# A token mixer in units of 256 tokens: stationary weights, attention in rounds of four heads, 256-wide taps

## The chip, the core and the metric

The kernel runs on one core of a Trainium2 chip. The metric is the device time of the whole launch in microseconds (us); lower is better. Engines: PE (TensorE, matmuls; PEld is its weight load), DVE (VectorE), ACT (ScalarE), POOL (GpSimd), SP (SyncE, which only issues DMAs here).

## What is computed

One layer over 2048 prompt tokens and 64 sample tokens of width 1024. Cut to what matters here:

```python
mod = silu(c) @ w_ada + b_ada; sh1, sc1, g1, sh2, sc2, g2 = split(mod, 6)
proj = (x * (1 + sc1) + sh1) @ w_in          # 1024 -> q 512, k 128, v 128, a 512, g 512
attn = attention(q, k, v)                    # 8 heads of 64, 2 kv heads; each 64-token chunk sees 192 keys
                                             # + relative bias, + one sink logit per head
u    = a * sigmoid(g); y = depthwise_conv(u, 31 taps) + b_dw; conv = silu(layer_norm(y))
x1   = layer_norm(ALPHA * x + (1 + g1) * (concat(attn, conv) @ w_out)) * ln1_g + ln1_b
h2   = x1 * (1 + sc2) + sh2
out  = layer_norm(ALPHA * x1 + (1 + g2) * hierarchical_moe(h2)) * ln2_g + ln2_b   # 4x4 experts, top 2
```

The outputs also hold the last keys, values and convolution inputs. Products with `w_in`, `w_out` and the expert weights are made as three fp16 matmuls (hi*hi, hi*lo, lo*hi), the rest in fp32.

## The kernel before, in words

`build` runs five phases with a barrier between them: `setup` (modulation vectors, splitting of weights into hi and lo), `mix` (the token mixer up to the router logits), `route` (slots of the tokens), `experts`, and `finish` (gather of the expert rows, second layer norm, outputs).

`mix` (L499) walks 17 tiles: tile 0 holds the 64 sample tokens, tiles 1 to 16 hold 128 prompt tokens each. Each engine has its own stream of instructions, in an order written out by hand (`step(i)`, repeated by `over_steps`, L97, with a hardware loop over pairs of steps), and the streams meet in semaphores. In step i tile i is projected, tile i-1 has its attention and its convolution taps, tile i-2 has the convolution's layer norm and the output product, and tile i-3 has the residual, the first layer norm, `h2` and the router.

- PE (L1121): `product` (L1092) has the 128 tokens of a tile as the stationary operand and moves 512 (for k and v 256) columns of weights through them, in 24 matmuls for each bank: q, kv, g, a, then two output halves. The tokens by features result of q, k and u (and of the attention output o) is then transposed back (`turn_in`, L1084). Scores are made in four rounds of two heads (L1104); the two heads of a round read the same 64 partitions. Probabilities are transposed, and then are the stationary operand of the value product (L1192, 64 columns).
- DVE (L971): the taps (L946, L969) are 31 x 4 operations of 128 columns for each tile, each of which adds one shifted window times a weight column to a PSUM sum. `TAP_CUTS` sets between which taps the other work stands: score rounds with bias and running minimum (L985), statistics (L995, L1021), the gate (L1059), logits (L1064), the lo halves (L1011, L1078).
- ACT (L781): all copies out of PSUM, exponentials (L874), layer-norm scaling (L811, L845), `hT`, `pT` and `h2T` copies.
- POOL (L722): input modulation (L718, L720), gating and residual of the output (L737, L740; `x_res` is a second load of x by SP, L676), powers for the layer norms (L727, L745), `h2` (L754, L756), gain and offset of the first layer norm (L760, L762).
- In `finish` PE adds x1 and the picked expert rows in PSUM with an identity matrix (L1947, L1949).

## Time and profile before

| | us |
|---|---|
| median of 3 runs | 1631.21 (1630.44 to 1633.43) |
| the profiled execution, its own time | 1632.99 |
| span of its trace | 1631.2 |
| PE, DVE, ACT, POOL busy in the span | 1398.7, 1300.8, 795.6, 533.2 |
| mean granted TensorE clock | 0.938 |

Busy time of an engine is the sum of its instructions; a matmul's end is modelled, so that in a run of matmuls the distance between starts, and not the duration, is the price of one. A clock of 1.00 is 2.4 GHz, 0.50 is 1.2 GHz.

### The profile page before, as it was taken

To read this page: it belongs to the slowest core of one execution; us is meant where nothing else is said; L and a number is where in the kernel's file an instruction comes from. 1 tells how busy PE (TensorE), PEld (TensorE's weight loads), DVE (VectorE), ACT (ScalarE), POOL (GpSimd) and SP (SyncE) were. 2 spreads that over 40 slices of the span, in tenths; PEclk is the share of its full clock that TensorE was granted. 3 is DMA by queue.
4 is the path that set the end of the run, shared out by engine and by line. 5 is a ranking of instruction groups with operands and counts; after the bars stand their busy time and mean duration, and the time that the engine had idled before them with its cause. 6 is when DMAs were issued, how large, how long until landed. Compare 5 with 4: busy or idle time off the path is not lost. (4 is left out here: it accounts for less than half of the span.)

```text
span 1631.2 us, 25759 instructions
## 1 busy us (share of the span) xinstructions
PE 1398.7 (86%) x7082; PEld 774.3 (47%) x7082; DVE 1300.8 (80%) x3336; ACT 795.6 (49%) x1443; POOL 533.2 (33%) x388
## 2 busy tenths in 40 slices
PE   5987899999999999999997643899999999997565
PEld 1113555666656666666665322444444454443221
DVE  0521999989989898989999126899989999995588
ACT  0411344444344434444443200788888888885122
POOL 0002024455544344445544430122222222220653
PEclk9998899999999999999997665899999999998798
DMA  9955002111110111111111128557996322232897
GB/s 323 399 218 170 16 1 79 53 53 52 52 51 28 39 52 39 52 52 52 39 43 41 39 87 287 185 201 266 333 346 256 117 104 103 104 114 99 233 331 245
DMA packets 90720, 218.28 MB, mean 134 GB/s; under 512 B 8034, under 2 KB 42758, under 8 KB 88591
## 3 DMA queue, kind: packets, MB, share of 16 engines
q1 hardware_dynamic: 65554, 136.25, 23.3%
q0 software_dynamic: 11808, 43.00, 8.8%
q10 hardware_dynamic: 13277, 38.20, 6.0%
q14 instruction: 61, 0.50, 0.1%
q8 instruction: 20, 0.33, 0.1%
HBM read 165.90 MB, written 51.56 MB: 133 GB/s over the span
## 5 line engine op out<-in xcount | busy, mean ns | idle before, releaser
L969 DVE SCALAR_TENSOR_TENSOR y_sum<-uT,w_dw_cols,y_sum 128x128 f32<-128x128 f32 (+1 forms) x1972 | 511.2, 344 | 0.0
L1690 DVE SCALAR_TENSOR_TENSOR w_gate_up_lo<-w_gate_up_ring,w_gate_up_hi 128x2048 f16<-128x2048 f16 x96 | 219.4, 2287 | 35.0 <-ACT w_gate_up_hi L1612 35.0
L1612 ACT ACTIVATE w_gate_up_hi<-w_gate_up_ring 128x2048 f16 x96 | 182.8, 1907 | 60.4 <-SPq L1570 39.5
L1096 PE MATMUL bank<-w_in_hi,hT_hi 128*128 128x512 f16 (+3 forms) x544 | 193.9, 356 | 1.1 <-DVE hT_lo L1078 1.1
L1096 PE MATMUL bank<-w_in_lo,hT_hi 128*128 128x512 f16 (+3 forms) x544 | 193.6, 356 | 0.0
L1096 PE MATMUL bank<-w_in_hi,hT_lo 128*128 128x512 f16 (+3 forms) x544 | 193.2, 355 | 0.0
L1593 POOL COPY slot_index<-slot_token 128x1 int32 (+1 forms) x48 | 57.0, 1188 | 350.1 <-PE eturn L1754 307.5
L1733 PE MATMUL ps_up<-w_gate_up_hi,slot_rowsT_hi 128*128 128x512 f16 x384 | 147.2, 383 | 21.8 <-DVE slot_rowsT_lo L1715 21.8
L1733 PE MATMUL ps_up<-w_gate_up_lo,slot_rowsT_hi 128*128 128x512 f16 x384 | 146.8, 382 | 0.0
L1733 PE MATMUL ps_up<-w_gate_up_hi,slot_rowsT_lo 128*128 128x512 f16 x384 | 146.7, 382 | 0.0
L727 POOL TENSOR_TENSOR y_small<-y_small,mhalf 128x1 f32<-128x1 f32 (+1 forms) x17 | 9.3, 549 | 364.3 <-DVE y_small L1000 364.3
L1721 DVE SCALAR_TENSOR_TENSOR w_down_lo<-w_down_ring,w_down_hi 128x2048 f16<-128x2048 f16 x48 | 109.7, 2286 | 7.4 <-ACT w_down_hi L1666 7.4
L1096 PE MATMUL bank<-w_out_hi,mixT_hi 128*128 128x512 f16 (+1 forms) x272 | 104.9, 386 | 0.4 <-DVE logits L1064 0.4
L1096 PE MATMUL bank<-w_out_lo,mixT_hi 128*128 128x512 f16 (+1 forms) x272 | 104.7, 385 | 0.0
L1096 PE MATMUL bank<-w_out_hi,mixT_lo 128*128 128x512 f16 (+1 forms) x272 | 104.6, 384 | 0.0
L903 ACT COPY pT<-turn 128x512 f32<-128x512 f32 x60 | 33.8, 587 | 127.1 <-PE turn L1089 127.1
L419 PE MATMUL ps_mod<-w_ada_ring,c_silu 128*2 128x512 f32 x192 | 87.4, 610 | 8.3 <-DVE c_silu L434 4.3
L1666 ACT ACTIVATE w_down_hi<-w_down_ring 128x2048 f16 x48 | 91.8, 1911 | 4.9 <-issue 1.7
L1949 PE MATMUL ps_v<-expert_pick,ident 128*128 128x512 f32 (+1 forms) x68 | 42.3, 707 | 42.2 <-DVE expert_pick L1900 42.2
L1096 PEld LDWEIGHTS bank<-w_in_hi,hT_hi 128*128 128x128 f16 (+1 forms) x544 | 53.9, 99 | 51.6 <-ACT v L803 4.1
L940 ACT CAST mixT_hi<-turn 128x512 f16<-128x512 f32 (+1 forms) x17 | 9.7, 573 | 140.6 <-PE turn L1089 140.6
L1096 PEld LDWEIGHTS bank<-w_in_hi,hT_lo 128*128 128x128 f16 (+1 forms) x544 | 54.0, 99 | 50.4 <-issue 1.8
(256 smaller groups left out, 2935.9 us busy)
## 6 DMA issues: line engine op xcount, KB each, us to landing
w_ada_ring<-in_w_ada SPq DMA_DIRECT2D x12, 2048.0 KB, 14.7
expert_rows<-out_rows ACTq DMA_DIRECT2D x48, 512.0 KB, 2.7
w_gate_up_ring<-in_w_gate SPq DMA_DIRECT2D x16, 1024.0 KB, 8.7
w_gate_up_ring<-in_w_up SPq DMA_DIRECT2D x16, 1024.0 KB, 12.0
w_down_ring<-in_w_down SPq DMA_DIRECT2D x16, 1024.0 KB, 12.9
x_h<-in_x_prompt SPq DMA_DIRECT2D x16, 512.0 KB
x_res<-in_x_prompt SPq DMA_DIRECT2D x16, 512.0 KB, 3.3
hidden<-h SPq DMA_DIRECT2D x16, 512.0 KB, 2.6
```

The costliest lines, as they stand in the source:

```text
L419: mm = pe.matmul(ps_mod[c % 2][:], c_silu[:, k:16:KD], w_ada[:, c % ADA_RING, k, :], start=(k == 0), stop=(k == KD - 1))
L903: last = act.copy(pT[:, f % 2].rearrange("p h k q -> p (h k) q"), w[:, :, :])
L940: act.copy(mixT[0][:, 0:4, :n], turn_bank("o", 0)[:, :, :n]).then_inc(oT_hi_ready, 1)
L969: dve.scalar_tensor_tensor(total, u, w, y_sum[:, c, :n], ALU.mult, ALU.add).then_inc(taps_done, 1)
L1096: mm = pe.matmul(out, x[xp][:, k, :n], w[wp][:, k, cols], start=(k == 0 and wp == xp), stop=(k == KD - 1 and xp == 1))
L1593: pool.tensor_copy(index[:, c:c + 1], K["slot_token"][:, tile_at(j)]).then_inc(index_ready, 1)
L1612: act.activation(gate_up_parts[0][:, at, k:k + KD // 2, :, :].rearrange("p k a n -> p (k a n)"), w_gate_up[:, bass.ds(b, 1), k:k + KD // 2 ...
L1666: act.activation(down_parts[0][:, c, :, :].rearrange("p k n -> p (k n)"), w_down[:, bass.ds(b, 1), :, :].rearrange("p b k n -> p (b k n)") ...
L1690: dve.scalar_tensor_tensor(flat[1], w_gate_up[:, bass.ds(b, 1), k, :, :].rearrange("p b k a n -> p (b k a n)"), W_SCALE, flat[0], ALU.mult ...
L1721: dve.scalar_tensor_tensor(flat[1], w_down[:, bass.ds(b, 1), :, :].rearrange("p b k n -> p (b k n)"), W_SCALE, flat[0], ALU.mult, ALU.subt ...
L1733: mm = pe.matmul(out, x, w, start=(k == 0 and xp == wp), stop=(k == blocks - 1 and xp == 1))
L1949: pe.matmul(ps_v[b][h][:n, :], ident[:n, :n], picked[:n, pb, cols], start=False, stop=True).then_inc(added, 1)
```

## The change

`mix` is written anew, unrolled over ten steps (no hardware loop), in units: unit 0 is tiles 0 to 2 (320 tokens), units 1 to 7 are two tiles (256 tokens) each. Step i projects unit i; unit i-1 (`now`: its rounds, `subs`: its tiles) has attention, the second half of its taps and the convolution's layer norm; the first tile of unit i-1 has its output product at the end of step i, the last tile of it in step i+1. `late` are the tiles of unit i-2 but the last, `last` is the last one: residual, layer norm, h2, router.

- Projection: `w_in` blocks of 128 columns are stationary, the unit's tokens move (256 columns, 320 in unit 0); results come out features by tokens, so that q, k and u are not transposed, and v is. `fills_of` lists the PSUM banks filled: 7 for a unit, 14 for unit 0. `w_in`'s q columns and `w_out`'s rows are put in another order in `setup`.
- Attention: two rounds of four heads for a tile. Scores of the two kv heads read partitions 0-63 and 64-127 and write two banks. In the value product the values are stationary (64 columns) and the probabilities of two heads move (256 columns); the two kv heads write PSUM partitions 0-63 and 64-127. The reciprocal sums are spread over partitions by four more small matmuls in each round, copied by ACT, and DVE multiplies.
- Taps: two channel blocks at a time over 256 columns (350 in unit 0). Half 0 of a unit runs in step i, half 1 in step i+1.
- Router: eight blocks into four groups of 32 PSUM partitions, then one matmul that adds them.
- The residual x is added to `v1` by a DMA that POOL issues (accumulating), `x_res` and L740 go; the layer norm writes into `v1` itself, so that there is one buffer for both; `ln1_b` is no longer added in `mix` but by one more matmul for each bank in `finish`. `h2` vectors stay.
- PSUM: `turn` and `prod` are two banks each, used in turn by all (`turn_users`, `product_users`); a user waits until the one before the last has been emptied.

ACT's order in step i: `copy_out` of late (with `normalise` at once for all but the last of late); exponentials round 0; `carry`; evict fill 0; probabilities 0; exponentials 1; normalise late; scale and top (`attention_scale`, `attention_top`) 0; probabilities 1; exponentials 2; evict fill 2; scale and top 1; probabilities 2; exponentials 3; `turned_h2` of late; `copy_out(last, 0)`; router parts; `copy_out(last, 1)`; scale and top 2; probabilities 3, scale and top 3; in step 1 rounds 4 and 5; normalise last; for each tile of subs `conv_normalise`, evict fill 4 or 5, `conv_affine`, `conv_top`; evict fill 6; values; `turned_h2` of last; `top_hidden` of the next unit; router parts of last.

The diff, cut to the parts that the text speaks of:

```diff
+def fills_of(u):
+    if not 0 <= u < UNITS:
+        return []
+    if u == 0:
+        return [(name, (c,)) for c in range(CB) for name in "ga"] + [("q", (g,)) for g in range(GROUP)] + [("k", (0,)), ("v", (0,))]
+    return [("g", (0, 1)), ("a", (0, 1)), ("g", (2, 3)), ("a", (2, 3)), ("q", (0, 1)), ("q", (2, 3)), ("kv", (0, 1))]
...
+    def gate(t):
+        n = tile_tokens(t)
+        if t <= 1:
+            pool.wait_ge(gate_row_loaded, 16 * (t + 1))
+        for h in range(2):
+            cols = slice(h * 512, (h + 1) * 512)
+            pool.wait_ge(out_copied, 2 * t + h + 1)
+            pool.tensor_tensor(v1[:n, cols], v1[:n, cols], rows[:n, 2, cols], ALU.mult).then_inc(gated, 1)
+        src = a["x_sample"] if t == 0 else a["x_prompt"][tile_rows(t), :]
+        pool.wait_ge(gated, 2 * t + 2)
+        pool.dma_start(v1[:n, :], src, accum_op=ALU.add).then_inc(residual_added, 16)
...
+    def copy_out(t, h):
+        n = tile_tokens(t)
+        act.wait_ge(out_done, 2 * t + h + 1)
+        if h == 0 and t > 0:
+            act.wait_ge(n1_stored, 16 * t)
+        act.copy(v1[:n, h * 512:(h + 1) * 512], prod_bank("out", t, h)[:n, :]).then_inc(out_copied, 1)
...
+    def attention_top(t, r):
+        n, m = tile_tokens(t), round_no(t, r)
+        act.wait_ge(o_ready, m + 1)
+        if t >= 3:
+            act.wait_ge(out_done, 2 * (t - 2) + 2)
+        act.copy(mixT[0][:, 2 * r:2 * r + 2, cols_of(t)], o_norm[:, m % 2, :, :n]).then_inc(o_hi_ready, 1)
...
+        base = TAP_OPS * (2 * u + half)
...
         for k in range(first, last):
-            for c in range(CB):
-                u = M["uT"][:, p, c, k:k + n]
-                w = M["w_dw"][:, c, k:k + 1]
+            if k == TAPS - 1 and u > 0 and half == 0:
+                dve.wait_ge(y_turned, subs_of(u)[0])
+            for b in range(2):
+                c = 2 * half + b
+                window = M["uT"][u % 2][:, c, k:k + w]
+                weight = M["w_dw"][:, c, k:k + 1]
                 if k == 0:
-                    b = M["cols"][:, B_DW + c:B_DW + c + 1]
-                    if not is_tile(j, 0):
-                        dve.wait_ge(taps_done, count(TAP_OPS, j, c + 1 - CB))
-                    dve.tensor_scalar(y_sum[:, c, :n], u, w, b, ALU.mult, ALU.add).then_inc(taps_done, 1)
+                    if base > 0:
+                        dve.wait_ge(taps_done, base - 1 + b)
+                    dve.tensor_scalar(y_sum[b][:, 0:w], window, weight, M["cols"][:, B_DW + c:B_DW + c + 1],
+                                      ALU.mult, ALU.add).then_inc(taps_done, 1)
                 else:
-                    dve.wait_ge(taps_done, count(TAP_OPS, j, (k - 1) * CB + c + 1))
-                    total = y[:, p, c, :n] if k == TAPS - 1 else y_sum[:, c, :n]
-                    dve.scalar_tensor_tensor(total, u, w, y_sum[:, c, :n], ALU.mult, ALU.add).then_inc(taps_done, 1)
...
+    def normalise_attention(t, r):
+        n, m = tile_tokens(t), round_no(t, r)
+        dve.wait_ge(r_copied, m + 1)
+        dve.wait_ge(pv_done, m + 1)
+        dve.tensor_tensor(o_norm[:, m % 2, :, :n], prod_bank("o", (t, r), 0)[:, 0:2 * n].rearrange("p (g q) -> p g q", g=2),
+                          o_norm[:, m % 2, :, :n], ALU.mult).then_inc(o_ready, 1)
...
+        def before_taps(first, end):
+            if subs:
+                taps(w, 1, first, end)
+        def next_taps(first, end):
+            if i < UNITS:
+                taps(i, 0, first, end)
+        if i == 0:
+            for f in range(fills):
+                if fills_of(i)[f][0] == "a":
+                    gate_u(i, f)
+        for t, r in now[0:1]:
+            scores(t, r)
+        for t in late[:-1]:
+            statistics(t)
+            shift(t)
+        before_taps(0, 6)
+        for t in late[-1:]:
+            statistics(t)
+        before_taps(6, 8)
+        for t, r in now[1:2]:
+            scores(t, r)
+        for t, r in now[0:1]:
+            reciprocals(t, r)
+        for t in late[-1:]:
+            shift(t)
+        before_taps(8, 11)
+        if i > 0 and fills:
+            gate_u(i, 1)
+        for t, r in now[0:1]:
+            normalise_attention(t, r)
+        for t, r in now[2:3]:
+            scores(t, r)
+        for t, r in now[1:2]:
+            reciprocals(t, r)
+        before_taps(11, 16)
+        for t, r in now[1:2]:
+            normalise_attention(t, r)
+        for t, r in now[3:4]:
+            scores(t, r)
+        for t, r in now[2:3]:
+            reciprocals(t, r)
+        before_taps(16, 24)
+        for t in late:
+            save_logits(t)
+        before_taps(24, TAPS)
+        next_taps(0, 4)
+        for t in last:
+            statistics(t)
+        next_taps(4, 6)
+        for t in last:
+            shift(t)
+        for t, r in now[2:3]:
+            normalise_attention(t, r)
+        for t, r in now[3:4]:
+            reciprocals(t, r)
+        if i > 0 and fills:
+            gate_u(i, 3)
+        for t, r in now[3:4]:
+            normalise_attention(t, r)
+        for t, r in now[4:]:
+            scores(t, r)
+            reciprocals(t, r)
+            normalise_attention(t, r)
+        at = 6
+        for t in subs:
+            conv_statistics(t)
+            next_taps(at, at + 2)
+            conv_shift(t)
+            next_taps(at + 2, at + 5)
+            conv_silu(t)
+            at += 5
+        next_taps(at, 24)
+        for t in subs_of(i + 1):
+            rest_hidden(t)
+        for t in last:
+            save_logits(t)
+        next_taps(24, TAPS)
 @block.tensor
...
+    def project(u, f):
+        name, blocks = fills_of(u)[f]
+        n = unit_tokens(u)
+        if f == 0:
+            pe.wait_ge(hT_ready, 2 * subs_of(u)[-1] + 2)
+        bank = wait_prod("f", u, f)
+        for x, c in enumerate(blocks):
+            at = (K0, V0)[x] if name == "kv" else {"g": G0 + c * P, "a": A0 + c * P, "q": Q0 + c * P, "k": K0, "v": V0}[name]
+            for k in range(KD):
+                for wp, xp in ((0, 0), (0, 1), (1, 0)):
+                    mm = pe.matmul(bank[:, x * n:(x + 1) * n], M["w_in"][wp][:, k, at:at + P], hT[xp][:, k, 0:n],
+                                   start=(k == 0 and wp == xp), stop=(k == KD - 1 and wp == 1))
+        mm.then_inc(proj_done, 1)
...
+            pe.wait_ge(scores_used, 4 * m)
+        for e in range(2):
+            for s in range(KV):
+                d = slice(s * HD, (s + 1) * HD)
+                if t == 0:
+                    keys = M["kT_sample"][d, lo:hi]
+                else:
+                    first = P * ((t - 1) % 2)
+                    keys = M["kT"][d, first + lo:first + hi]
+                mm = pe.matmul(score[s][:n, e, lo:hi], qT[d, 2 * r + e, cols_of(t)], keys, start=True, stop=True)
+        mm.then_inc(scores_done, 1)
...
+        pe.wait_ge(pT_ready, halves_before(t, r) + len(halves))
+        bank = wait_prod("o", (t, r), 0)
+        for x, (kt, nk) in enumerate(halves):
+            for s in range(KV):
+                mm = pe.matmul(bank[s * HD:(s + 1) * HD, 0:2 * n].rearrange("p (g q) -> p g q", g=2),
+                               M["V"][:nk, slots[kt], s * HD:(s + 1) * HD], pT[:nk, kt, 2 * s:2 * s + 2, :n],
+                               start=(x == 0), stop=(x == len(halves) - 1))
+        mm.then_inc(pv_done, 1)
+        pe.wait_ge(rden_ready, m + 1)
+        bank = wait_turn("r", (t, r), 0)
+        for e in range(2):
+            for s in range(KV):
+                x = 2 * s + e
+                mm = pe.matmul(bank[s * HD:(s + 1) * HD, e, :n], rden[:n, m % 2, x:x + 1].to_broadcast([n, HD]), ident[:n, :n],
+                               start=True, stop=True)
+        mm.then_inc(r_turned, 1)
...
+    def router(t):
+        n = tile_tokens(t)
+        pe.wait_ge(h2T_ready, 2 * t + 2)
+        bank = wait_prod("router", t, 0)
+        for half in range(2):
+            for b in range(4):
+                k = 4 * half + b
+                mm = pe.matmul(bank[32 * b:32 * b + 32, 0:n], M["w_router"][:, k, :], h2T[:, k, :n], start=(half == 0), stop=(half == 1))
+        mm.then_inc(parts_done, 1)
+    def join_logits(t):
+        n = tile_tokens(t)
+        pe.wait_ge(parts_copied, t + 1)
+        bank = wait_turn("lg", t, 0)
+        pe.matmul(bank[:n, 0, 0:NR], part_logits[:, :n], M["regroup"][:], start=True, stop=True).then_inc(logits_done, 1)
...
+        turn_x(t)
+    for i in range(UNITS + 2):
+        now, subs, late, last = stages(i)
+        fills = len(fills_of(i))
+        def fill(f):
+            if f < fills:
+                project(i, f)
+        def probabilities(n):
+            for t, r in now[n:n + 1]:
+                turn_probs(t, r)
+            for t, r in now[n + 1:n + 2]:
+                score_round(t, r)
+        def attend(n):
+            for t, r in now[n:n + 1]:
+                weigh_values(t, r)
+        for t, r in now[0:1]:
+            score_round(t, r)
+        fill(0)
+        probabilities(0)
+        fill(1)
+        attend(0)
+        probabilities(1)
+        fill(2)
+        attend(1)
+        probabilities(2)
+        for t in late[:-1]:
+            turn_h2(t)
+            router(t)
+            join_logits(t)
+        for t in late[-1:]:
+            turn_h2(t)
+        for t in last:
+            out_half(t, 0)
+        for t in late[-1:]:
+            router(t)
+        for t in last:
+            out_half(t, 1)
+        for t in late[-1:]:
+            join_logits(t)
+        attend(2)
+        probabilities(3)
+        fill(3)
+        attend(3)
+        for n in range(4, len(now)):
+            probabilities(n)
+            attend(n)
+        for n, t in enumerate(subs):
+            turn_y(t)
+            fill(4 + n)
+            turn_z(t)
+        for f in range(4 + len(subs), fills):
+            fill(f)
+        if i < UNITS:
+            turn_values(i)
+        for t in last:
+            turn_h2(t)
+        if i in (0, UNITS - 1):
+            turn_u(i)
+        for t in subs_of(i + 1):
+            turn_x(t)
+        for t in last:
+            router(t)
+            join_logits(t)
+        for t in subs[:-1]:
+            out_half(t, 0)
+            out_half(t, 1)
...
         for h in range(2):
             cols = slice(h * 512, (h + 1) * 512)
+            if t == 0 and h == 0:
+                pe.wait_ge(ones_ready, 1)
+                pe.wait_ge(offset_loaded, 16)
             pe.matmul(ps_v[b][h][:n, :], ident[:n, :n], x1[xb][:n, cols], start=True, stop=False)
+            pe.matmul(ps_v[b][h][:n, :], ones[:, :n], ln1_offset[:, cols], start=False, stop=False)
             pe.wait_ge(gated, 2 * t + h + 1)
             pe.matmul(ps_v[b][h][:n, :], ident[:n, :n], picked[:n, pb, cols], start=False, stop=True).then_inc(added, 1)
```

## Rows read from the trace of the kernel before

**Rows 1.** Stages by window (start and end, length, engines' busy us, clock, DMA, GB/s).
```profile
325.80:868.50 542.70, 530.52 (x3125) 334.47 (x3124) 508.13 (x1873) 233.72 (x636) 249.28 (x154) 1.00 0.12 46
868.50:968.50 100.00, 57.84 (x249) 39.81 (x248) 37.52 (x132) 26.28 (x60) 47.74 (x31) 0.67 0.11 41
```

**Rows 2.** Timeline, PE: first scores of steps 5 and 17 (start, length, what).
```profile
325.76 1.99 PE L1117 MATMUL score<-kT,qT 64*128 64x256 f32 x8
...
868.50 1.99 PE L1117 MATMUL score<-kT,qT 64*128 64x256 f32 x8
```

**Rows 3.** Timeline, PE, within one step: products, transposes, values, router.
```profile
463.55 0.38 PE L1096 MATMUL bank<-w_in_lo,hT_hi 128*128 128x512 f16 x1
463.77 0.38 PE L1096 MATMUL bank<-w_in_hi,hT_lo 128*128 128x512 f16 x1
...
471.31 0.27 PE L1096 MATMUL bank<-w_in_lo,hT_hi 128*128 128x256 f16 x1
471.42 0.27 PE L1096 MATMUL bank<-w_in_hi,hT_lo 128*128 128x256 f16 x1
...
487.06 1.86 PE L1173 MATMUL bank<-w_router,h2T 128*128 128x20 f32 x16
488.76 1.07 PE L1089 MATMUL turn<-ident,probs 128*128 128x128 f32 x8
```

**Rows 4.** Timeline, DVE: taps of 64 and of 128 columns, a score pair.
```profile
159.96 6.99 DVE L969 SCALAR_TENSOR_TENSOR y_sum<-uT,w_dw_cols,y_sum 128x64 f32<-128x64 f32 x36
...
499.07 9.39 DVE L969 SCALAR_TENSOR_TENSOR y_sum<-uT,w_dw_cols,y_sum 128x128 f32<-128x128 f32 x36
...
509.76 0.48 DVE L985 CUSTOM_DVE_ANT_0 probs<-score,bias,nsink 128x256 f32<-128x256 f32 x1 [0.18 <-PE score L1117]
...
510.17 0.48 DVE L985 CUSTOM_DVE_ANT_0 probs<-score,bias,nsink 128x256 f32<-128x256 f32 x1
```

**Rows 5.** Timeline, ACT: one exponential, probabilities, the convolution's tanh in step 17.
```profile
477.82 0.49 ACT L874 ACTIVATE probs<-probs,nmax 128x257 f32<-128x257 f32 x1
489.51 1.07 ACT L903 COPY pT<-turn 128x512 f32<-128x512 f32 x2 [6.72 <-PE turn L1089]
...
920.76 0.63 ACT L834 ACTIVATE y_tok<-conv 128x512 f32<-128x512 f32 x1
```

**Rows 6.** Timeline, DVE: statistics of the convolution, step 17.
```profile
914.57 0.70 DVE L995 BATCH_NORM_STATS2 y_stat<-turn 128x6 f32<-128x512 f32 x1 [15.26 <-PE turn L1089]
```

**Rows 7.** Timeline, POOL: first modulation, gating of one tile.
```profile
127.32 2.33 POOL L718 TENSOR_TENSOR x_h<-x_h,rows 64x1024 f32<-64x1024 f32 x1 [83.89 <-DMA rows<-vec_rows]
...
466.53 2.49 POOL L737 TENSOR_TENSOR v<-v,rows 128x512 f32<-128x512 f32 x2
```

**Rows 8.** DMA issues (size, median us to landing).
```profile
x_res<-in_x_prompt SPq DMA_DIRECT2D x16, 512.0 KB, 3.3
expert_pick<-expert_rows,pair_slot POOLq DMA_INDIRECT x34, 10.5
```

**Rows 9.** Windows of 2 us: PE light and idle, then dense (columns as rows 1).
```profile
918.00:920.00 2.00, 0.66 (x4) 0.42 (x4) 0.26 (x1) 1.25 (x4) 2.00 (x2) 0.80 0.00 0
920.00:922.00 2.00, 0.00 (x0) 0.00 (x0) 0.66 (x2) 1.36 (x4) 1.31 (x2) 0.50 0.00 0
...
902.00:904.00 2.00, 2.00 (x6) 0.76 (x5) 0.00 (x0) 0.74 (x4) 0.00 (x0) 0.50 0.00 0
906.00:908.00 2.00, 2.00 (x11) 0.91 (x10) 0.00 (x0) 0.00 (x0) 0.00 (x0) 1.00 0.04 8
```

**Rows 10.** Timeline, PE: first dense products of step 17.
```profile
900.75 0.63 PE L1096 MATMUL bank<-w_out_hi,mixT_hi 128*128 128x512 f16 x1
```

**Rows 11.** Timeline, PE: one tile of `finish`.
```profile
1543.65 1.13 PE L1949 MATMUL ps_v<-expert_pick,ident 128*128 128x512 f32 x2 [1.71 <-DVE expert_pick L1900]
1544.61 1.02 PE L1947 MATMUL ps_v<-x,ident 128*128 128x512 f32 x2
```

1363 lines of the change are left out of this document (772 added, 591 removed).

## The prediction

> **What bounds the kernel now.** The profile's slices show the launch in stages; the mixer runs from about 118 to 968 us, and only it and `finish` are edited in earnest. I read first the windows of the mixer [rows 1]: over twelve steps (steps 5 to 16, starts in rows 2, 542.7 us, 45.2 us a tile) PE is busy 530.5 us and DVE 508.1. Both are nearly full, PE a little more, and the clock is 1.00. So a tap saved on DVE alone would bring nothing: PE has to get shorter too, and the order of waits between the two has to stay as tight as it is. The last 100 us [rows 1] are a drain with PE at 58 us and a clock of 0.67. The timelines of PE, DVE, ACT and POOL then give the price of each operation, and the DMA list those of transfers.
>
> **Prices.** PE at full clock: matmuls of 512 moving columns start 0.22 us apart and of 256 columns 0.11 apart [rows 3], so a fill of two blocks (48 matmuls) is 5.2 us and an output half (24) 5.2, exactly as before: the projection of two tiles costs 36.6 us on either side, since 256-column matmuls cost half of 512-column ones. Unit 0 (14 blocks of 320 columns, 0.136 each by proportion) takes 45.6 against 3 x 18.2 for three tiles. Eight transposes take 0.9 [rows 3]. Four head scores of 256 columns take 1.99 [rows 2]; a round after the change has four. The value product after the change is four fp32 matmuls of 256 columns, the same 2.0 by that row, and the four that spread the reciprocals have 128 columns, 1.0. The router's eight blocks take 1.8 [rows 3]. In all three the groups use disjoint partitions. The trace has no such pair side by side, so a round costs between 5.0 (one after the other) and 2.5 (pairs in parallel), the router 1.8 to 0.5. I take the lower ends, because nothing in a pair shares rows, columns or output, and keep the upper for a rival. Transposes of q, k, u and o go (13 for a tile), v's comes (1).
>
> The Trainium skill (TensorEngine Tiling (Array Packing), Key Properties) says that tiles of the array run independently and in parallel, but that changing the tiling mode drains the engine, which speaks against such short groups. No row of before shows either; by parallel tiles the sum is the forecast's, by serial ones the second rival's.
>
> PE for a unit is then 36.6 + 20.7 (outputs) + 4 x 2.5 + 3.6 (probabilities) + 5.6 (h2, x, y, z, v) + 1.3 (router and its sum) = 78 us, against 91 for two tiles.
>
> DVE: 36 taps of 64 columns take 6.99 us and of 128 columns 9.39 [rows 4], 1.04 ns a column and 0.128 fixed. A 256-column tap is 0.394 (between 0.27 with nothing fixed, and 0.52, two of today's), a 350-column one 0.492. A unit's 124 taps are 48.9 us against 64.8 for two tiles; scores stay 0.41 a head [rows 4]. DVE for a unit is 69 us against 85. So busy sums alone promise 13 us of 91. ACT stays near 35 us of a unit and POOL loses its residual adds and the offset; neither bounds.
>
> **The order of waits in a steady step.** I follow the four streams from the first score (time 0), with 0.2 to 0.3 us for each hand-over. Score 0, fill 0, probabilities 0 (DVE scores 1.6, four exponentials of 0.49 [rows 5] hidden behind the fill), score 1, fill 1, attend 0, fill 2, attend 1, score 3: PE is full and reaches 26.3. Then h2 of late, output half (5.2), router, output half (5.2) and the router's sum: 38.9. DVE reached `save_logits(late)` at 34.7 and idles 4.2. From 39.1 it has 14 taps (5.5), 8 taps (3.2), statistics of last (1.8), 4 taps (1.6) and only then `normalise_attention` of round 2, at 51.8. ACT stands in `attention_top(2)` until then, and the copies of probabilities 3 (2 x 0.54 [rows 5]) are queued behind it, so PE, which finished fill 3 at 46.7, waits until 53.5. Attend 3 ends at 54.9. Then the layer norm of the convolution, tile by tile: from statistics (start 914.6 [rows 6]) to the end of the tanh (921.4 [rows 5]) today takes 6.8; with fill 4's eviction put between and DVE's 0.6 it is 8.2 a tile, with only 10 taps of cover: to 71.8. Eight steps of taps (6.3) to 78.1; `rest_hidden` of the next unit, gated by the two-bank ring of transposes, to 82.6; the two output halves of the first tile to 92.9. So 93 us at full clock, though no engine is busy over 78: three stretches are chains over all engines.
>
> The clock adds to it. PE idles 6.8 us ahead of attend 3 and is light for 9 us around the transposes. In step 17 PE does little after 914.5; the clock falls at about 919 [rows 9]. It comes back only after some 4.7 us of dense products (first at 900.75 [rows 10]; 0.50 in 902-904, 1.00 at 906 [rows 9]). At half clock attend 3 and transposes cost 2 more, a following fill 2 to 3, partly covered: I add 3, between 0 and 8. A steady step is 96, against 90.5 for two tiles today.
>
> **Edges.** The start: modulation of tile 0 begins at 127.3 [rows 7], three tiles at 4.7 give 141.3, transposed and split by 144.2; unit 0's fills end at 192.3 (2.5 of cold clock). DVE's half 0 (62 x 0.492) and the new unit's hi/lo end at 207, and step 1 is DVE's: half 1 (30.5), four score rounds, gates and 12 narrow taps to 250, then rounds 4 and 5 one after another without cover (11 each) to 273, three convolution norms to 298, hi/lo to 305, four output halves to 326. Step 2 then stalls: `v1` serves residual and norm, so `copy_out(1)` waits until tile 0 has been gated, summed, normalised, given h2 (4.7) and gain, and stored, which starts only behind score 0: fill 0 is 17 us late. Unit 2 starts in effect at 343; today tile 5's step starts at 325.8 [rows 2]: +17. Six steps (units 2 to 7) are 576 against 542.7: +33.
>
> The drain: step 8, no fills, still has 24.4 us of taps and the waits above: output of tile 15 ends at 75. Tile 15's residual, norm and h2 (20 us) must be transposed before tile 16's output half, by the order on PE. That ends at 107, its copy, gate (2.5 [rows 7]), DMA, norm, h2 and router end at 129. Today it is 100 [rows 1]: +29, taken as +30.
>
> The accumulating DMA: a plain load lands in 3.3, the gathers under contention in 10.5 [rows 8]; I take 5.5 with its issue, nearer the plain one as DMA is idle here. In `finish` 34 added matmul pairs (0.86 at full clock, from 1543.65 to 1544.61 and 1.02 [rows 11]) are 29 us of PE, beside DVE, which paces that stage; I take +3, between 0 and 29. `setup`: more and shorter splits beside PE's matmuls and loads, nothing; if the cover is thin, 3. The instruction stalls of the hardware loop go, inside the 5.5 us difference of a step.
>
> Sum against the profiled execution's own 1632.99 us (1.8 above the median, 1631.21): +17 +33 +30 +3 = **1716 us**. Its own range is 1670 to 1755.
>
> **The rivals.**
> *Faster: the waits close up.* If attention's round 2 and the norms fit into the slack, the step falls to PE's 78 plus the 2 it idles now: 480 against 542.7 is -63; the edges keep 10 and 20, finish 3: 1603. For it: DVE would be busy 69 of 80, and all prices are bounded above by today's rows. Against it: `normalise_attention(2)` stands behind 30 taps and the statistics of last. It decides when a step is under 88. Chance 0.25.
> *No overlap.* Matmul groups in disjoint partitions run one after another: 2.5 more a round, 1.3 more for each router, 11 of it on the path: a step of 107, 1782. For it: only that the pairs of before, in the same rows, are serial. Chance 0.17.
> *The accumulating DMA lands in 12.* Statistics of late then hold DVE, behind it score round 1 and all after: 6.5 a step and 5 for each of three tiles of the drain: 1770. For it: the gathers [rows 8]. Chance 0.13.
> *It doesn't do what it says*, as to the transposes or taps: excluded by the diff.
>
> **How the numbers follow.** The forecast's case has 0.45. The range reaches from the faster rival's centre to just above the serial one: 1605 to 1785, with some 0.2 outside. A measurement tells apart about 0.2% (3.3 us). Faster by more: 0.23, nearly all of the first rival; within: 0.03; slower: 0.74.
>
> **What would show it.** First scores of successive steps 96 us apart; DVE's idle time released by the router's sum and by ACT's copy of the spread sums; PE's idle before the round 3 value product released by ACT's probabilities; a clock under 1.00 in steady steps; 17 us without products at the start of unit 2; taps of 256 columns near 0.39 apart; score pairs of a round starting together. I am wrong if steps are under 88 us apart, or if PE is busy nearly all the step.

## The result, and the profile after

The changed kernel takes 1743.31 us (median of 4 runs, 1738.53 to 1748.83), the kernel before beside it 1632.32 (1630.44 to 1634.62): a ratio of 1.0674, 95% interval 1.0647 to 1.0701. The forecast was 1716: the measured time lies 27 us above it and inside the range of 1605 to 1785. The profiled execution took 1748.83, with a span of 1747.1, 5.5 us above the median.

First the page of the changed kernel: busy times, the clock in 40 slices, and three groups (busy us, mean ns, then the idle time ahead of them and what ended it).

```profile
PE 1394.6 (80%) x8054; PEld 807.5 (46%) x8054; DVE 1182.1 (68%) x2276; ACT 771.8 (44%) x1341; POOL 484.1 (28%) x389
...
PEclk9996987888999989898999866699999999999698
...
L1296 DVE SCALAR_TENSOR_TENSOR y_sum<-uT,w_dw_cols,y_sum 128x256 f32<-128x256 f32 (+1 forms) x928 | 383.6, 494 | 0.0
...
L1310 DVE CUSTOM_DVE_ANT_0 probs<-score,bias,nsink 128x256 f32<-128x256 f32 (+2 forms) x136 | 56.1, 468 | 74.6 <-PE score L1529 74.6
...
L1550 PE MATMUL prod<-pT,V 128*64 128x256 f32 (+2 forms) x264 | 44.0, 461 | 62.4 <-ACT pT L1053 62.1
```

DVE does 119 us less than before and PE 4 less, and yet the kernel is longer: both now wait, DVE 74.6 us for PE's scores (1.0 before) and PE 62 us for the transposed probabilities that ACT copies. The windows of four steady steps and of the drain (columns as in [rows 1]) say the same where before PE was busy 530.5 of 542.7 us at a clock of 1.00:

```profile
465.75:561.98 96.23, 84.50 (x647) 60.59 (x646) 71.61 (x192) 36.04 (x91) 37.31 (x26) 0.95 0.16 45
561.98:659.41 97.43, 85.75 (x647) 61.20 (x646) 71.54 (x192) 36.06 (x91) 37.31 (x26) 0.93 0.16 44
659.41:756.32 96.91, 85.17 (x648) 60.91 (x647) 71.54 (x192) 36.04 (x91) 37.31 (x26) 0.95 0.16 44
756.32:852.24 95.92, 84.23 (x648) 60.42 (x647) 71.54 (x192) 36.05 (x91) 37.30 (x26) 0.95 0.12 34
942.36:1082.40 140.04, 70.89 (x392) 39.70 (x392) 46.18 (x135) 37.01 (x89) 48.61 (x35) 0.73 0.17 45
```

The timeline of PE, cut to first scores of steps and long waits (start, length, what, idle time before and its releaser), answers to [rows 2]:

```profile
338.22 1.13 PE L1529 MATMUL score<-kT,qT 64*128 64x256 f32 x8
357.78 0.37 PE L1508 MATMUL prod<-hT_hi,w_in_hi 128*128 128x256 f16 x1 [18.43 <-ACT v L1025]
465.75 1.13 PE L1529 MATMUL score<-kT,qT 64*128 64x256 f32 x8
561.98 1.13 PE L1529 MATMUL score<-kT,qT 64*128 64x256 f32 x8
614.87 1.97 PE L1550 MATMUL prod<-pT,V 128*64 128x256 f32 x8 [6.30 <-ACT pT L1053]
632.92 1.12 PE L1576 MATMUL turn<-ident,y_tok 128*128 128x128 f32 x4 [2.83 <-ACT y_tok L1149]
642.81 0.44 PE L1583 MATMUL turn<-ident,vT 128*128 128x128 f32 x2 [1.08 <-ACT vT L1097]
646.58 1.18 PE L1604 MATMUL turn<-ident,x_h 128*128 128x128 f32 x8 [0.87 <-DVE hT_lo L1393]
...
1078.09 1.97 PE L1613 MATMUL turn<-ident,h 128*128 128x128 f32 x8 [16.50 <-POOL h L955]
```

To see where the 116 us between the two spans come from, read five marks in every trace: where setup's last transpose starts (L453, L427 before), the first score of step 2, that of step 3, that of step 8, and the last router sum, then the first product of `finish` and the end. From the changed kernel's and all later runs' traces (us; "five steps" is from the first score of step 3 to that of step 8; the last of them, step 7, is 4 to 12 us shorter than the four full ones before it; differences can be off by 0.1 from rounding; e7 was executed once; the kernel before had a median of 1635.0 to 1636.7 beside the experiments, and ratios are against that):

| kernel | setup ends | step 2 starts | step 2 | five steps | drain | finish | median |
|---|---|---|---|---|---|---|---|
| before | 117.2 | | | 452.3 (ten tiles at 45.2) | 99.7 | 127.5 | 1632.3 |
| forecast | 117.2 | 326 | 113 | 480 | 129 | 130.5 | 1716 |
| changed | 126.1 | 338.2 | 127.5 | 476.6 | 140.0 | 132.0 | 1743.3 |
| e1 | 125.1 | 333.0 | 124.4 | 457.4 | 136.8 | 131.7 | 1719.7 |
| e2 | 126.1 | 330.7 | 124.9 | 446.5 | 135.7 | 132.5 | 1706.9 |
| e3 | 125.5 | 336.7 | 125.4 | 475.6 | 138.8 | 131.6 | 1743.2 |
| e4 | 119.6 | 331.0 | 127.5 | 475.7 | 138.5 | 134.8 | 1742.4 |
| e5 | 124.1 | 332.2 | 110.9 | 446.2 | 117.9 | 131.7 | 1676.2 |
| e6 | 126.4 | 331.8 | 108.1 | 470.7 | 116.7 | 131.8 | 1697.9 |
| e7 | 125.6 | 343.3 | 128.5 | 493.9 | 139.7 | 134.3 | 1778.1 |
| e8 | 165.0 | 375.8 | 127.5 | 476.6 | 139.5 | 127.2 | 1780.1 |
| e9 | 125.2 | 333.1 | 112.1 | 448.6 | 116.8 | 131.2 | 1683.1 |
| e10 | 126.2 | 321.4 | 104.5 | 432.8 | 118.9 | 131.5 | 1646.7 |
| e11 | 126.1 | 321.6 | 104.7 | 434.2 | 107.9 | 131.3 | 1637.5 |
| e12 | 124.2 | 322.1 | 104.9 | 442.8 | 109.9 | 132.3 | 1647.7 |

The line "forecast" is the prediction's own working. Steady steps were forecast to 1% (the four full ones take 96.6 us on average, for 96); the 33 us that the span has beyond the forecast's sum lie in setup (9), steps 0 and 1 (3), step 2 (14.5) and the drain (11), less 3.4 in the steps and 1 behind the mixer.

### The profile page after: what moved, and what is told of

Read it like the earlier page. It is cut to its first block and busy times, and to the rows that moved or that the text cites. A ratio compares the mean times of both kernels' runs of the same rounds, so it can differ in the third digit from the quotient of the medians.

```text
span 1747.1 us, 24233 instructions
## 1 busy us (share of the span) xinstructions
PE 1394.6 (80%) x8054; PEld 807.5 (46%) x8054; DVE 1182.1 (68%) x2276; ACT 771.8 (44%) x1341; POOL 484.1 (28%) x389
## 5 line engine op out<-in xcount | busy, mean ns | idle before, releaser
L1296 DVE SCALAR_TENSOR_TENSOR y_sum<-uT,w_dw_cols,y_sum 128x256 f32<-128x256 f32 (+1 forms) x928 | 383.6, 494 | 0.0
L1508 PE MATMUL prod<-hT_hi,w_in_hi 128*128 128x256 f16 (+1 forms) x896 | 256.1, 286 | 21.1 <-ACT v L1025 18.4
L1508 PE MATMUL prod<-hT_lo,w_in_hi 128*128 128x256 f16 (+1 forms) x896 | 255.4, 285 | 0.0
L1508 PE MATMUL prod<-hT_hi,w_in_lo 128*128 128x256 f16 (+1 forms) x896 | 254.7, 284 | 0.0
L1508 PEld LDWEIGHTS prod<-hT_hi,w_in_hi 128*128 128x128 f16 x896 | 90.9, 101 | 44.7 <-issue 25.3
L1310 DVE CUSTOM_DVE_ANT_0 probs<-score,bias,nsink 128x256 f32<-128x256 f32 (+2 forms) x136 | 56.1, 468 | 74.6 <-PE score L1529 74.6
L1640 PE MATMUL prod<-w_out_hi,mixT_hi 128*128 128x512 f16 (+1 forms) x272 | 105.6, 388 | 0.8
L1640 PE MATMUL prod<-w_out_lo,mixT_hi 128*128 128x512 f16 (+1 forms) x272 | 105.1, 386 | 0.0
L1640 PE MATMUL prod<-w_out_hi,mixT_lo 128*128 128x512 f16 (+1 forms) x272 | 104.8, 385 | 0.0
L445 PE MATMUL ps_mod<-w_ada_ring,c_silu 128*2 128x512 f32 x192 | 89.6, 622 | 14.5 <-DMA w_ada_ring<-in_w_ada 9.1
L1508 PEld LDWEIGHTS prod<-hT_lo,w_in_hi 128*128 128x128 f16 x896 | 90.7, 101 | 16.1
L1508 PEld LDWEIGHTS prod<-hT_hi,w_in_lo 128*128 128x128 f16 x896 | 90.6, 101 | 16.4
```

What stands on the lines that cost most here:

```text
L445: mm = pe.matmul(ps_mod[c % 2][:], c_silu[:, k:16:KD], w_ada[:, c % ADA_RING, k, :], start=(k == 0), stop=(k == KD - 1))
L1296: dve.scalar_tensor_tensor(total, window, weight, y_sum[b][:, 0:w], ALU.mult, ALU.add).then_inc(taps_done, 1)
L1310: dve.tensor_tensor_reduce(probs[:n, x, lo:hi], score[s][:n, e, lo:hi], M["bias"][:n, h, lo:hi], -1.0, M["nsink"][:n, h:h + 1], ALU.add, A ...
L1508: mm = pe.matmul(bank[:, x * n:(x + 1) * n], M["w_in"][wp][:, k, at:at + P], hT[xp][:, k, 0:n], start=(k == 0 and wp == xp), stop=(k == KD ...
L1640: mm = pe.matmul(bank[:n, :], mixT[xp][:, k, cols_of(t)], M["w_out"][wp][:, k, h * 512:(h + 1) * 512], start=(k == 0 and wp == xp), stop=( ...
```

## The experiments

The theory taken into them: no engine's work sets the mixer, the orders in the four streams do. The rivals: PE's work at the clock it gets, or the overlap of matmuls.

### e1 and e2: DVE's order in the steady step

```diff
-                    before_taps(24, TAPS)
+                    before_taps(24, 27)
+                    (normalise_attention of round 2, reciprocals of round 3)
+                    before_taps(27, TAPS)
```

> Edit: in the changed kernel DVE does normalise_attention of round 2 and the reciprocals of round 3 after tap 26 of the half in hand instead of behind it, six taps of the next unit and the statistics of last. Theory (the chain through normalise_attention(2), ACT's copies and PE's round 3 product sets the step): PE's idle of 6.30 us ahead of the round 3 value product goes to under 1, the clock stays at 1.00 there, the convolution's norm starts 3 to 4 us earlier, a step is 92 to 94 us instead of 97.4, the whole 1715 to 1725 us. Rival (DVE's or PE's work sets the step, the wait only shows their slack): PE idles the same amount at another place, steps stay within 1 us of 97, the whole stays within 5 us of 1743.

Measured: 1719.72 us, 1.0499 of before (1.0446 to 1.0551). Theory held, with the four full steps at 92.3 us. Five steps fell from 476.6 to 457.4, 91.5 each. PE's wait for pT is gone; what is late next stands on PE's timeline in its place, `gate_u` of fill 3, which had been covered:

```profile
602.38 0.28 PE L1509 MATMUL prod<-hT_hi,w_in_hi 128*128 128x256 f16 x1 [3.50 <-DVE uT L1344]
```

```diff
-                    before_taps(16, 24)
+                    before_taps(16, 28)
                     (logits of late, then as e1 with tap 28 for 27)
-                    next_taps(0, 4); statistics(last); next_taps(4, 6)
+                    next_taps(0, 3); statistics(last); next_taps(3, 4)
```

> Edit: as the run before, and DVE also has four more taps ahead of save_logits(late) (28 instead of 24), and only four taps of the next unit ahead of normalise_attention of round 3 instead of six. Theory of chains: DVE's idle of 4.06 us ahead of the logits shrinks to about 1, and its convolution norms start 5 to 7 us earlier than in the changed kernel; a step is 88 to 91 us, the whole 1695 to 1710. Rival (the second half of the step, the convolution norms with 2.8 us of wait each and PE's transposes, gives the gain back): no more than 1 us a step over the run before.

Measured: 1706.93 us, 1.0427 (1.0386 to 1.0469); 89.3 us a step, both inside theory's ranges. So two moves of a few DVE instructions give 6 us of a 95 us step, with not one instruction less. This is the theory's half of the matter, and the prediction's stated reason against its faster rival.

### e3 and e7: do groups in disjoint partitions overlap?

The loops of the scores; those of the value product are turned in the same way:

```diff
-                    for e in range(2):
-                        for s in range(KV):
+                    for s in range(KV):
+                        for e in range(2):
```

> Edit: the loops of score_round and weigh_values are turned, so that matmuls that follow one another use the same 64 partitions, and the pairs in disjoint partitions are no longer neighbours; the results are the same. Theory (neighbours in disjoint rows or columns overlap): eight score matmuls take about 1.9 to 2.1 us from first to next instead of 1.0, the value product 1.8 instead of 0.9, so 1.8 a round, 7 a unit, 5 to 7 of it on the path: a step of 102 to 105, the whole 1775 to 1795. Rival (each matmul of 256 columns in 64 partitions takes half as long anyway, the pairing does nothing): same durations, 1743 within 5 us.

Measured: 1743.20 us, no difference from the changed kernel. Taken alone it would say that the pairing does nothing. But the rival had still another reading: PE might start an instruction for the free rows ahead of those that wait for the busy ones. e7 keeps number and size of the score instructions and takes the second group of rows away (so the second kv head's scores are not the right ones):

```diff
-                            d = slice(s * HD, (s + 1) * HD)
+                            d = slice(0, HD)
```

> Edit: in the changed kernel both kv heads' scores read partitions 0 to 63, so that all eight instructions of a round use the same rows (the second kv head's scores are computed from the first's q and k; their number and size are the same). Theory (different rows overlap, in whatever order they are issued): the eight start 0.22 us apart as before the change and a round's scores last 1.99 us instead of 1.13, 3.4 us more a unit, the mixer 15 to 28 us longer. Rival (the shorter round has another cause, two banks for instance): still 1.13 us and no change.

The score round on PE's timeline in e3 and, second, in e7:

```profile
652.76 1.14 PE L1529 MATMUL score<-kT,qT 64*128 64x256 f32 x8
```

```profile
571.60 1.99 PE L1529 MATMUL score<-kT,qT 64*128 64x256 f32 x8
```

e7's round is 1.99 us, as in [rows 2], its instructions start 0.22 apart, and a step is 98.8 instead of 95.3 (493.9 over five): 4 x 0.86 = 3.4. The mixer from setup's end to the last router sum is 979.8 us against 956.3. Both statements set against each other before e3 fall, the one on neighbours and the one that pairing does nothing. Rows decide, and not the two banks, which e7 keeps. In e3 too the eight start in pairs, 0.02 us apart or less, though four in a row of the kernel's text use the same partitions. A trace doesn't name the partitions of an instruction, so that the later ones are started ahead is inferred from the pairs and the unchanged 1.14 us. That the Trainium skill (TensorEngine Tiling (Array Packing), Key Properties) lets different tiles run in parallel, the trace agrees with; of the drain that it names for a change of mode no more than 0.1 us is visible on either side of a round: the second pair starts 0.32 us after the first, where the others are 0.22 apart, the fourth at 0.76, and the next product, of 128 rows, at 1.07.

### e4 and e8: setup and finish

```diff
-        pieces += [(... two halves of 64 rows of w_out ...) for g in range(GROUP)]
+        pieces += [(... one piece of 128 rows ...) for k in range(KD)]   # and w_in in one section
```

> Edit: setup of the changed kernel loads and splits w_in and w_out in the pieces and order of the kernel before (no permuted q columns, no half pieces of w_out), so the attention part of the output product is made with rows in another order; everything else is the changed kernel. Theory (the half pieces and extra splits delay the w_ada loads that PE waits for): the last transpose of setup starts at 117 to 118 us instead of 126.1, PE's waits for w_ada_ring go from 9.1 to about 4 us, the whole 1733 to 1737. Rival (the 9 us come from something else, as where the buffers lie or chance in the loads): start stays at 124 to 127, 1743 within 4.

Measured: 1742.44 us, unchanged as a whole; its setup ends at 119.61, 6.5 us earlier, and the mixer's end is 9.7 earlier (1072.7 against 1082.4). The gain goes again behind the mixer, where routing, experts and finish take 670.1 us against 664.7. In e4 the rows of `w_out` stand in another order than the attention output that they multiply, so the product is another one. That this changes the choice of experts and so the time is likely but was not looked at; e7, whose scores are other ones too, takes 670.9 us there, and the changed kernel and the ten other runs 660 to 668. So its whole time says nothing about setup; only the stage does. There the theory held in direction: eleven traces with the changed setup end it at 124.1 to 126.4, this one at 119.6, for 117 to 118 expected and 117.2 before, and PE's waits for w_ada are 6.1 us, for about 4. Which of the two edits does it is open.

```diff
-        two dma_start of 64 rows (heads g and GROUP + g)
+        one dma_start of w_out[0, 0:512].rearrange("(s g d) c -> g s d c")[g]
...
-                        pe.matmul(ps_v[b][h][:n, :], ones[:, :n], ln1_offset[:, cols], start=False, stop=False)
```

> Edit: in the changed kernel setup loads each permuted chunk of w_out with one DMA of 128 rows instead of two of 64, and finish leaves out the matmul that adds ln1_b (ln1_b is left out of x1 there). Theory for setup (the half pieces delay the loads that PE waits for): the last transpose of setup starts at 118 to 121 us instead of 125 to 126. Rival there: unchanged, the split in three sections is what costs. Theory for finish (the added matmuls cost 4 to 5 us beside DVE): from its first product to the end 127 to 128 us instead of 132. Rival there: 131 to 132. The whole 1732 with both, 1743 with neither.

Measured: 1780.07 us, 37 slower, where a gain was expected. PE's last transpose of setup in the changed kernel, in e4 and in e8, and the wait of e8's ACT for one such piece:

```profile
126.14 0.31 PE L453 MATMUL ps_vec<-ident,vec 128*96 128x128 f32 x1 [1.37 <-DVE vec L495]
```

```profile
119.61 0.42 PE L453 MATMUL ps_vec<-ident,vec 128*96 128x128 f32 x1 [1.37 <-DVE vec L495]
```

```profile
164.99 0.45 PE L453 MATMUL ps_vec<-ident,vec 128*96 128x128 f32 x1 [1.37 <-DVE vec L495]
...
126.41 1.06 ACT L395 ACTIVATE w_out_hi<-raw_weights 128x1024 f16<-128x1024 f32 x1 [15.90 <-DMA raw_weights<-in_w_out]
```

Each of the four pieces of 512 KB whose source has an outer dimension of 2 holds ACT for 14.5 to 18.5 us, where the plain pieces behind them hold it for 0.2 to 2 (1.6 to 5 in the changed kernel, halves and plain pieces alike); DVE stands behind ACT, and PE waits 17 us for DVE's modulation rows. The Trainium skill (DMA: Bandwidth & Descriptors, Why a DMA increments its semaphore by 16 and not by 1) says that the slowest dimension sets over how many engines a DMA is spread; the trace agrees in the direction, and its engines were not counted. So e8 doesn't say what the half pieces cost. The finish half was as expected: 127.2 us without the matmul of `ln1_b` against 132.0, so that matmul costs 4.8 us.

### e5: a second buffer, and the end of the drain

```diff
+        def v1(t):
+            return x_h[:, 0, :] if t in (0, TILES - 1) else v1_held
...
-                    if h == 0 and t > 0:
+                    if h == 0 and 1 < t < TILES - 1:
                         act.wait_ge(n1_stored, 16 * t)
...
+                    if i == UNITS + 1:
+                        (both output halves of tile 16 ahead of turn_h2(15))
```

The diff is cut. With the buffer, in step 2 ACT's norm of the first late tiles goes behind the first exponentials and an eviction, and POOL gates the next tile ahead of `h2` of the one before.

> Edit: on top of e2_order, tiles 0 and 16 have their residual and norm in a second buffer (slot 0 of x_h, free at those times), copy_out(1) and copy_out(16) no longer wait for a store, and in the last step both output halves of tile 16 come ahead of tile 15's h2 on PE and ACT. Theory (the single v1 stalls step 2, and the order stalls the drain): PE's wait of 18.5 us for ACT's copy at the start of step 2 goes to under 2, the second stretch is 105 to 110 us instead of 124.9; the drain is 25 to 30 us shorter, as one of its two waits of 16.4 us and an output product go beside the other; the whole 1655 to 1670. Rival (the chain of tile 0 is needed anyway: DVE's statistics stand ahead of its second score round and stall just as long): step 2 stays above 118, and the whole is 1675 to 1690.

Measured: 1676.24 us, 1.0234 (1.0190 to 1.0278): above theory's range and inside the one that the rival named for the whole. The stages speak for the theory: step 2 fell from 124.9 to 110.9, where the rival wanted over 118. The drain fell from 135.7 to 117.9, 18 us for the 25 to 30 expected, and that is what is missing in the whole. The 18 us wait at the start of step 2 is gone, but not all it hid; PE's waits in step 2 of e5:

```profile
350.85 1.12 PE L1569 MATMUL turn<-ident,rden 128*64 128x128 f32 x8 [3.92 <-DVE rden L1326]
369.35 0.43 PE L1633 MATMUL prod<-h2T,w_router 128*32 128x64 f32 x16 [2.95 <-ACT h2T L1185]
```

A further 4.81 us (1.68 in the changed kernel) go by ahead of the second late tile's h2, until DVE has taken the first one's logits out of the bank.

### e6: filling a short wait

```diff
+                        if n == 1 and len(subs) == 2:
+                            fill(6)
                         turn_z(t)
```

> Edit: on top of e5_second_buffer, fill 6 comes ahead of the second tile's turn_z on PE (ACT evicts it ahead of conv_affine), gate_u of fill 3 ahead of the statistics of last on DVE, and the logits of late's first tile are saved four taps after round 3's scores. Theory (what is left in a step are three short waits of PE, 2.9 for y_tok, 1.4 to 3.0 for uT and 1 to 2.3 for hT_lo): a step goes from 90.7 to 85 to 87 us, the whole 20 to 35 us under e5_second_buffer. Rival (POOL's and ACT's chain to the first tile's conv and the transposes of x set the end of the step, PE only waits elsewhere): under 1.5 us a step, under 10 in all.

Measured: 1697.90 us, 22 slower than e5, against theory and rival: 94.1 us a step. By the trace PE's wait of 2.9 us is filled with a product of 5.2, but the second tile's norm comes that much later, and DVE and then the transposes of x stand behind it. The edit is three in one; the other two are in e10 as well, without harm, which points at the fill. PE's and DVE's timeline of e6:

```profile
615.54 1.94 PE L1619 MATMUL turn<-ident,x_h 128*128 128x128 f32 x8 [6.23 <-DVE hT_lo L1405]
...
606.27 0.69 DVE L1376 SCALAR_TENSOR_TENSOR conv<-y_tok,conv 128x512 f32<-128x512 f32 x1 [4.02 <-ACT y_tok L1171]
```

### e9 and e12: an operation of one column held by POOL

In a steady step of the changed kernel DVE's one-column `conv_shift` takes 1.49 and 2.11 us. DVE's and POOL's timelines side by side:

```profile
621.39 1.49 DVE L1361 SCALAR_TENSOR_TENSOR y_small<-y_aggr,y_small 128x1 f32<-128x1 f32 x1
629.94 2.11 DVE L1361 SCALAR_TENSOR_TENSOR y_small<-y_aggr,y_small 128x1 f32<-128x1 f32 x1
```

```profile
620.52 2.35 POOL L953 TENSOR_TENSOR h<-v,rows 128x1024 f32<-128x1024 f32 x1
629.70 2.34 POOL L924 TENSOR_TENSOR x_h<-x_h,rows 128x1024 f32<-128x1024 f32 x1
```

Both ends fall together: 622.88 and 622.87, 632.05 and 632.04. Of the 17 `conv_shift` of the trace the 13 that take 1.48 us or more all end within 0.03 us after a POOL operation of 128x1024, and the other 4, with none beside them, take 0.14 to 0.16. The taps between them, which read one operand from PSUM, run on at 0.394 us.

```diff
                             conv_power(subs[n + 1])
+                            pool.wait_ge(y_shift_ready, subs[n + 1] + 1)
```

> Edit: on top of e5_second_buffer, POOL waits after each conv_power until DVE's conv_shift is done, before it starts its next operation of 128x1024. Theory (DVE's one-column operation on SBUF tiles is held until the POOL operation running beside it ends: in the changed kernel it takes 1.49 and 2.11 us beside POOL's 2.35 us and ends with it, 0.15 where POOL is idle): conv_shift falls to 0.15 us, each convolution norm is 1.3 to 2.0 us shorter, a step 87 to 88 us instead of 90.7, the whole 15 to 25 us under the 1676 of e5. Rival (the length is that of the semaphore's way from POOL, or the norms are covered by fills 5 and 6): conv_shift as long as now or steps within 1 us of 90.7, and the whole within 5 of 1676 or above, as POOL's h2 comes later.

Measured: 1683.12 us, 1.0274 (1.0214 to 1.0334), no faster than e5. The views of this line, all 17 instances, in the changed kernel and in e9 (ns min/median/max):

```profile
L1361 DVE SCALAR_TENSOR_TENSOR y_small<-y_aggr,y_small x17: 143/1486/2292, 287.9 to 1009.2; 128x1 f32<-128x1 f32 x16, 64x1 f32<-64x1 f32 x1
```

```profile
L1371 DVE SCALAR_TENSOR_TENSOR y_small<-y_aggr,y_small x17: 146/153/161, 283.2 to 952.4; 128x1 f32<-128x1 f32 x16, 64x1 f32<-64x1 f32 x1
```

The hold is shown and gone; the time isn't, since another wait took its place (in e9's step at 625.7 PE's wait for y_tok falls from 2.83 to 0.93 us, but the one for hT_lo grows from 2.29 to 3.27, and the clock is 0.94 instead of 0.98). e12 asks again when the waits around it are closed; it is e11 without POOL's waits.

> Edit: as e11_tail, without the waits of POOL after conv_power (so DVE's conv_shift is again held beside POOL's operations of 128x1024). Theory (once the other waits are closed, the hold of 1.3 to 2.0 us a tile lies on the chain that ends the step): steady steps 87.5 to 90 us instead of 86 to 89, the whole 8 to 20 us over e11. Rival (the hold is covered, as e9 made nothing faster than e5): within 4 us of e11.

Measured: 1647.73 us, 1.0058 (1.0039 to 1.0077), against e11's 0.9992 (0.9972 to 1.0012): 10.2 us, 8.6 of them in the five steps, as theory said. The same 1.5 to 2 us a tile cost nothing in one order and 10 us in all in a tighter one. The Trainium skill (SBUF — State Buffer, SBUF: two separate sides) says that a DVE operation with two SBUF inputs and a GpSimd operation that reads SBUF hold a shared port against each other for a whole instruction; the trace agrees, 2.11 us for 0.15 with the end at POOL's.

### e10 and e11: the orders put together

```diff
-                    before_taps(16, 28)            # e10: DVE
+                    before_taps(16, 20); (logits of late's first tile); before_taps(20, 28)
-                        next_taps(at, at + 2); conv_shift(t); next_taps(at + 2, at + 5)
+                        next_taps(at, at + 1); conv_shift(t); next_taps(at + 1, at + 6)
-                        (rounds 4 and 5 each to its end)
+                        (scores and exponentials of the next round ahead of scaling the last)
```

(The diff is cut; `gate_u` of fill 3 moves too.)

> Edit: on top of e9_pool_waits, one tap less between conv_statistics and conv_shift and two more ahead of conv_silu, gate_u of fill 3 ahead of the statistics of last, the logits of late's first tile saved earlier, and rounds 4 and 5 of step 1 pulled into the pattern of the others (scores and exponentials of the next round ahead of the scaling of the one before). Theory (chains, not work, still set the step; PE's sum is 78): steady steps 85 to 87 us, step 1 8 to 12 us shorter, the whole 20 to 30 us under e9 and 1625 to 1640, so about the kernel before. Rival (PE's own work with the clock it gets, 82 of 90 us in e5, is now the bound): steps stay at 87 or more and the whole is over 1645.

Measured: 1646.71 us, 1.0064 (1.0036 to 1.0092): 36 us under e9, 7 above the range expected. Step 1 is 10 us shorter from first score to first score (112.4 for 122.5). Five steps are 432.8, 86.6 each; the four full ones are 87.5 each. So theory's range for a step is missed, and both figures that the rival named (87 or more, over 1645) are met: what is left of a step is mostly PE's own work at the clock that it gets.

```diff
-            return x_h[:, 0, :] if t in (0, TILES - 1) else v1_held        # e11
+            return x_h[:, t % 2, :] if t in (0, TILES - 2, TILES - 1) else v1_held
+                        (out_half(15, 0) between turn_y(16) and turn_z(16); tile 16's halves before turn_h2(15))
```

> Edit: on top of e10_all, the end of the mixer: tile 15 too has its residual and norm in a slot of x_h, the first output half of tile 15 stands between turn_y and turn_z of tile 16, tile 16's output halves come ahead of tile 15's h2 and copies and gates of both tiles follow at once. Theory (the drain is a chain of waits that can be laid beside each other): from the first score of step 8 to the last logits 102 to 108 us instead of 119, the whole 1630 to 1637, within 0.4% of the kernel before on either side. Rival (POOL's one stream of gates, h2 and gains sets the drain): 112 us or more, the whole 1640 to 1647.

Measured: 1637.53 us, 0.9992 of before (0.9972 to 1.0012), half a us above the range expected; the drain is 107.9 us, inside its range. This version equals the kernel before and doesn't beat it. Its windows of two steady steps and the drain:

```profile
602.43:691.67 89.24, 84.19 (x647) 59.41 (x646) 70.30 (x192) 36.06 (x91) 37.37 (x26) 0.96 0.17 48
691.67:777.66 85.99, 80.98 (x647) 58.46 (x646) 70.28 (x192) 35.98 (x91) 37.36 (x26) 1.00 0.14 38
860.46:968.40 107.94, 66.13 (x392) 37.13 (x392) 45.99 (x135) 36.58 (x89) 48.51 (x35) 0.81 0.21 59
```

In the second of them PE is busy 81.0 of 86.0 us at full clock: PE's work is now nearly all of the step. The same instructions take 84.2 where the clock is 0.96. PE's waits are the same in both steps (1.7 us for y_tok, 1.1 for vT, 1.7 for hT_lo), so the 3.3 us between them are the clock alone.

## Why the forecast was right in direction and 27 us short

**The prices held.** A 256-column tap was put at 0.394 us, and 16 take 6.33 (0.396 each). DVE's busy sum was 69 us a unit and is 71.5; 69.7 in e9, so most of the excess is the hold behind POOL. Pairs in disjoint partitions overlap, as the forecast took and e7 shows; the serial rival is out. Its price was tested for scores alone (0.86 us a round); the matmuls of values and spread sums start in pairs as well in the changed kernel's trace. PE's sum was put at 78 at full clock; e11's 81.0 is 3 more, hand-overs included. The sum that it was set against was too high: 91 for two tiles is about the length of two steps (90.5), and [rows 1] have PE busy 530.5 / 6 = 88.4. So at full clock PE's work fell by 7.4 us a unit and not by 13, and DVE's by 13.2 (from 84.7). In the forecast itself this changes nothing, as its step came from the waits, but the faster rival's 80 us a step rest on the 78, and it says why the best order tried gains so little.

**The order of waits held.** From the first score of the step at 561.98, forecast against trace: score 3 at 26.3 and 25.3; router's sum 38.9 and 38.5; DVE idle ahead of the logits 4.2 and 4.06; `normalise_attention(2)` 51.8 and 51.0; PE's wait for probabilities 6.8 and 6.30; attend 3 at 53.5 and 52.9; the step 96 and 97.4. e1 takes away just that wait, and a step gives back 3.8 us. (The rival's "30 taps" ahead of `normalise_attention(2)` are 26 by the forecast's own walk, 14, 8 and 4.) The clock's 3 us in a step were right in kind and low in size: 0.93 to 0.95 in the windows above, with the four matmuls of the value product behind the wait at 1.97 us for 1.08. PE is busy 84.2 to 85.8 us there, for 81.0 with as many instructions at a clock of 1.00 in e11, so 3.2 to 4.7 us.

**The faster rival** (a step under 88, the waits closed up) was a rival of this kernel's order and not of its arithmetic: e10 and e11 reach 86.6 and 86.8 with the same work (87.5 and 87.8 without the shorter last step, so just under the 88). It was rightly refused for the order as written. Priced at 1603, it had 80 a step, which no order tried here reached.

**Setup was the term taken at nothing,** with 3 if its cover were thin. It costs 8.9 (126.1 against 117.2), 6.5 of which e4 gives back. The cover named was PE's products; but PE itself waits for the loads of w_ada there, in the changed kernel and before (total, times, longest):

```profile
PE ps_mod L445 <- DMA w_ada_ring<-in_w_ada: 9.1, 3, 3.3
```

```profile
PE ps_mod L419 <- DMA w_ada_ring<-in_w_ada: 4.0, 2, 3.1
```

Why these loads land later, whether by the half pieces of w_out or the split of w_in, was not shown.

**Step 2** was steady plus a stall of 17. The stall was there, 18.43 us for ACT's copy, and e5 takes it away. What the step missed is that in step 2 there are two late tiles, so that a second h2, router and router's sum stand on PE, with waits of 2.95, 0.99 and 1.68 us; with their work and the clock behind the stall that is most of the 14.5 over the forecast (the clock is 0.84 in this step, for 0.95).

**The drain** was mis-sized by 11 (140.0 for 129): tile 15's and tile 16's chains to h2 were seen, 16.4 and 16.5 us of PE's idle time each; but the wait for probabilities is 10.89 there, without a fill to cover it, and the convolution's two norms stand bare with 5.07 and 5.52. In e2 the 10.89 is down to 1.21, but the first norm's 5.07 is up to 9.98, and the drain is 4 us shorter. e5 lays an output product between the two long waits, which become 8.43 and 8.93, and takes off 18, and e11 another 11 from e10's 118.9.

**The rest.** Finish was put at 3 and is 4.5, and e8 prices its added matmul at 4.8. The accumulating DMA was put at 5.5 and lands in 5.3, so that rival is out. Five steps were 476.6 for 480: the four full ones 386.5 for 384, and the last, taken as full, 90.1 for 96.

## What to carry to other kernels

Busy sums say what a change may bring, the order of waits what it does: here a unit had 13 us less work for DVE and 7 less for PE, and more than that was given back by stretches in which one engine's queue stood in front of what another waited for; two moves in DVE's order gave 36 us of 111 back. Take both sides of such a sum from the same kind of figure, busy time against busy time. Even e11, with a step of 86 to 89 us for 90.5, only equals the kernel before: it gains 31 us in steps 0, 1 and the five steps, and loses 33 in setup (9), step 2 (14), the drain (8) and behind the mixer (2). Cost the first and last steps, where units are larger and nothing covers them, as carefully as the steady one: in the changed kernel they were more than half of the loss (37 us in step 2 over two tiles' 90.5, 40 in the drain, 9 in setup, of 116 between the spans). Filling an idle gap with work longer than the gap makes what follows late, and an overlap that costs nothing in one order may cost in the next, so measure such a term again once the waits around it are closed.
